# NSA sample stages of a decoder step: score rows ordered by key-value group, each group's products in a 32-column strip of TensorE, and a ring of five value buffers

## The edit

- Rows are ordered by group, then sample, then head: row 32g+4b+n. `qz` becomes one weight tile of 32 columns per group and sample, and the scores (past and window) become four products per former pair of products' place, each with 32 weight columns and an output of its own 32 PSUM partitions (32g to 32g+31).
- The value products become one per group and row tile: 32 weight columns, 64 streamed columns (that group's values alone), again in the group's own strip. Selection and window sums stay apart; the softmax division moves behind the products, and the compressed and new-token branches no longer go through PE per sample.
- Softmax: the maximum is taken per block before the choice is known, masking and exponential run in four quarters, transposes and copies follow quarter by quarter, and the copies alternate between ACT and DVE.
- Loads: `page_loader` issues four pages per turn of the hardware loop. The value ring has five buffers, two of them in memory that other stages no longer need and one in `wk`. Sample 0's values are loaded by SP during the scores. The page table is read once. Small loads (new rows, queries, gates, constants) and `wk` move from ACT's queue to POOL's; `before` is loaded ahead of `wk`.
- The result is turned by one PE transpose; no trip through HBM. `nsa_out` takes it in two halves of 64 partitions. `nsa_heads` stores the samples' rows, queries and gates by group.

The diff, cut to its core:

```diff
+def page_loader(pt, src, dst, landed, b, first, end, step=4):
+    def load(eng):
+        with eng.Fori(first // step, end // step) as p:
+            for i in range(step):
+                page = eng.value_load(pt[0:1, bass.ds(p * step + i + NPAGE * b, 1)], min_val=0, max_val=src.shape[0] - 1)
+                eng.dma_start(dst[:, bass.ds(p * step + i, 1), :], src[bass.ds(page, 1)].rearrange("o p n -> p o n")
+                              ).then_inc(landed.sem, 16)
+    return load
...
 nsa_sample_scores, sync:
+            sync.dma_start(wV0[:], io["cache_wv"][j, 0]).then_inc(v0_in.sem, 16)
+            page_loader(pt, io["cache_v"][j], V0, v0_in, 0, 0, NPAGE)(sync)
 nsa_sample_scores, tensor:
-                    for gp in range(2):
-                        mm = pe.matmul(bs[:, q, :].rearrange("p (k n) -> p k n", k=4), qz[:, gp, b, :],
-                                       pages[u][:, 4 * q:4 * q + 4, PGC + gp * P:PGC + (gp + 1) * P],
+                    for g in range(NG):
+                        mm = pe.matmul(bs[32 * g:32 * g + 32, q, :].rearrange("p (k n) -> p k n", k=4), qz[:, g, b, :],
+                                       pages[u][:, 4 * q:4 * q + 4, PGC + g // 2 * P:PGC + (g // 2 + 1) * P],
...
 nsa_sample_attend, sync:
-            sync.dma_start(pt[:], io["page_table"]).then_inc(pt_in.sem, 16)
...
+            for b in range(1, NB):
+                if b == NVS - 1:
+                    sync.wait_ge(*at("win"))
+                if b >= NVS:
+                    sync.wait_ge(*at("pv", b - NVS + 1))
+                sync.dma_start(wV[b % NVS][:], io["cache_wv"][j, b]).then_inc(v_in[b % NVS].sem, 16)
+                load_values(sync, b, 0, NPAGE if b < 3 else NPAGE // 2)
-            sync.dma_start(io["s_o"].rearrange("b (h d) -> h b d", d=HD), fin[:]).then_inc(spilled.sem, 16)
-            sync.dma_start(o[:, :], io["s_o"]).then_inc(back.sem, 16)
 nsa_sample_attend, gpsimd:
+            pool.dma_start(before[:], io["c_before"]).then_inc(before_in.sem, 16)
+            for b in range(NB):
+                pool.dma_start(wk[:, b], io["cache_wkT"][j, b].rearrange("p g t n -> p g (t n)")).then_inc(wk_in.sem, 16)
 nsa_sample_attend, tensor:
+                for g in range(NG):
+                    mm = pe.matmul(bank[32 * g:32 * g + 32, WK, :], qz[:, g, b, :], wk[:, b, g // 2, :],
+                                   start=(b == 0), stop=(b == NB - 1))
+            def product(where, col, g, weights, values, first, last):
+                return pe.matmul(bank[32 * g:32 * g + 32, where, col:col + HD], weights[:, 32 * g:32 * g + 32],
+                                 values[:, g * HD:(g + 1) * HD], start=first, stop=last)
-                    pe.matmul(y[:, 0:KVW], probT[:, k, cols], V[u][:, k, :], start=(k == 0), stop=False)
+                    for g in range(NG):
+                        if k < NPAGE:
+                            mm = product(Y + b % 2, y_of(b, 0), g, probT[:, k, :], V[u][:, k, :], k == 0, k == NPAGE - 1)
+                        else:
+                            mm = product(Y + b % 2, y_of(b, 1), g, probT[:, k, :], wV[u][:, k - NPAGE, :], ...)
 nsa_sample_attend, scalar:
+            for b in range(3, NB):
+                if b >= NVS:
+                    act.wait_ge(*at("pv", b - NVS + 1))
+                load_values(act, b, NPAGE // 2, NPAGE)
```

More of the change, by code:

```diff
@@ L2367, in load_pages @@
         def load_pages(eng, b, first, end):
[L2369 to L2373, removed]
+            page_loader(pt, io["cache_kT"][j], pages[b % 2], pg_in[b % 2], b, first, end)(eng)
         @block.sync
@@ L2569, in nsa_sample_attend, with y_of @@
         past, win = prob[:, 0:PAST], prob[:, PAST:NK * P]
+        QP = PAST // 4
+        Y_C, Y, WK = 0, 1, 7
         def at(n, c=1):
             return sg[n].sem, sg[n].at(c)
[L2574 to L2581, removed]
+        def y_of(b, window):
+            return (2 * (b // 2) + window) * HD
@@ L2718, in _ @@
             link(dve.tensor_tensor(small[:, RD], small[:, RD], gate[:, 1:3], ALU.mult))
+            for a in range(2):
+                dve.tensor_scalar(rd[:, a, :], local.own[:, :], small[:, 11 + a:12 + a], None, ALU.mult)
             link(dve.tensor_tensor(small[:, WN], small[:, RD], small[:, EN], ALU.mult))
+            dve.wait_ge(*at("cmp"))
+            link(dve.tensor_tensor(mine_c[:], bank[:, Y_C, :].rearrange("p (b d) -> p b d", d=HD),
+                                   local.own[:, :].rearrange("p (b o) -> p b o", o=1).broadcast_to([P, NB, HD]), ALU.mult))
@@ L2724, in _ @@
             for b in range(NB):
-                y = bank[0:NH, b % NYB, :]
+                y = [bank[:, Y + b % 2, y_of(b, a):y_of(b, a) + HD] for a in range(2)]
                 dve.wait_ge(*at("pv", b + 1))
-                link(dve.tensor_copy(fin[:, b, :], y[:, KVW:KVW + HD]))
-                for g in range(NG):
-                    ins = dve.scalar_tensor_tensor(out=fin[:, b, :], in0=y[:, g * HD:(g + 1) * HD], scalar=own[:, g:g + 1],
-                                                   in1=fin[:, b, :], op0=ALU.mult, op1=ALU.add)
-                    if g < NG - 1:
-                        link(ins)
@@ L2736, in _ @@
+            for e in range(2):
+                ins = dve.scalar_tensor_tensor(out=fin2[:, e, :], in0=y[1], scalar=rd[:, 1, NB - 1:NB], in1=fin[:, :],
+                                               op0=ALU.mult, op1=ALU.add)
+            ins.then_inc(sg["out"].sem, 1)
             chain.close()
-    pt_in.close(16)
     wk_in.close(16 * NB)
-    in_.close(16 * len(consts))
-    loc_in.close(32)
-    spilled.close(16)
-    back.close(16)
+    before_in.close(16)
     for u in range(NVS):
```

263 lines of the change are left out of this document (147 added, 116 removed).

## What the kernel has to compute

```python
kc, vc = compress(concat([past_cmp, rows[:, :, :2]]), ...)      # 2048 past rows -> 127 compressed keys and values
s = einsum('btgnd,bcgd->btgnc', grp(q_nope), kc) * scale
p_cmp = masked_softmax(s, ...)
o_cmp = einsum('btgnc,bcgd->btgnd', p_cmp, vc)
score = einsum('btgnc,cj->btgj', p_cmp, cmp_to_sel(n_cmp, n_slc))
top, idx = lax.top_k(score, 16)                                 # 16 of 33 blocks of 64 rows, per group
o_sel = softmax(q_rope . keys of the chosen blocks) . their values
o_win = softmax(q_rope . keys of the last 512 rows) . their values
o = g[..., 0:1] * o_cmp + g[..., 1:2] * o_sel + g[..., 2:3] * o_win
```

## The kernel as it stood

| | |
|---|---|
| median of 3 runs | 5018.4 us (5014.05 to 5019.16) |
| the profiled execution, its own time | 5018.41 us |
| its span, first to last instruction | 5016.3 us |
| PE busy | 4326.1 us, 86% of the span |
| PE clock granted, mean | 0.901 of full speed |
| NSA sample scores, layer 0 | 498.9 to 823.5 us |
| NSA sample attention, layer 0 | 823.5 to 978.0 us |

### One profiled run, no edit

One profiled execution on the slowest core, in us unless ns is written; L12 is line 12 of the kernel. 1 busy time (PEld: TensorE's weight loads), 2 busy tenths in 40 slices (PEclk: granted clock), 3 DMA queues, 4 the chain that ended last, 5 costly groups with the idle time before them and its releaser, 6 DMA issues. The chain is left out here.

```text
span 5016.3 us, 75466 instructions
## 1 busy us (share of the span) xinstructions
PE 4326.1 (86%) x29540; PEld 3748.6 (75%) x29540; DVE 1760.1 (35%) x2751; ACT 1245.0 (25%) x1990; POOL 951.2 (19%) x681
## 2 busy tenths in 40 slices
PE   8679897799989549998799986899995879967999
PEld 8564685499978438888699983799894447836999
DVE  2457001133221653343433259433214840013332
ACT  3235111033200301111333132332222531112331
POOL 0424000033210032222233100233105320001330
PEclk9769998999989758888799998899995899988999
DMA  3200653422321010000223230222331025453232
GB/s 121 97 12 1 202 168 121 145 80 92 96 72 64 34 46 1 1 1 6 83 92 98 71 92 0 72 91 94 105 111 39 2 101 165 139 161 101 90 97 86
DMA packets 181574, 407.72 MB, mean 81 GB/s; under 512 B 42580, under 2 KB 98328, under 8 KB 180224
## 3 DMA queue, kind: packets, MB, share of 16 engines
q1 hardware_dynamic: 161064, 376.11, 23.2%
q10 hardware_dynamic: 19712, 26.85, 1.6%
q0 software_dynamic: 608, 2.10, 0.1%
HBM read 388.28 MB, written 33.46 MB: 84 GB/s over the span
## 5 line engine op out<-in xcount | busy, mean ns | idle before, releaser
L252 PE MATMUL acc<-h_hi,ffn_w_lo 128*128 128x260 f32 x2816 | 798.5, 284 | 22.4 <-DVE ffn_w_lo L236 22.4
L252 PE MATMUL acc<-h_lo,ffn_w_hi 128*128 128x260 f32 x2816 | 801.1, 284 | 0.0
L252 PE MATMUL acc<-h_hi,ffn_w_hi 128*128 128x260 f32 x2816 | 797.8, 283 | 0.0
L252 PEld LDWEIGHTS acc<-h_hi,ffn_w_lo 128*128 128x128 f32 x2816 | 535.1, 190 | 25.0 <-DVE ffn_w_lo L236 25.0
L252 PEld LDWEIGHTS acc<-h_hi,ffn_w_hi 128*128 128x128 f32 x2816 | 533.9, 190 | 0.0
L252 PEld LDWEIGHTS acc<-h_lo,ffn_w_hi 128*128 128x128 f32 x2816 | 532.3, 189 | 0.0
L231 ACT ACTIVATE ffn_w_hi<-ffn_w_raw 128x1024 fp32r<-128x1024 f32 (+1 forms) x240 | 275.1, 1146 | 1029.7 <-PE acc L252 1029.7
L2432 PE MATMUL bh<-pages,cmp_w 128*128 128x256 f32 x2048 | 458.0, 383 | 45.5 <-DMA pages<-in_cache_kT 45.5
L236 DVE TENSOR_TENSOR ffn_w_lo<-ffn_w_raw,ffn_w_hi 128x1024 fp32r<-128x1024 f32 (+1 forms) x240 | 347.7, 1449 | 408.1 <-ACT ffn_w_hi L231 408.1
L2432 PEld LDWEIGHTS bh<-pages,cmp_w 128*128 128x128 f32 x2048 | 388.8, 192 | 104.2 <-DMA pages<-in_cache_kT 46.4
L252 PE MATMUL acc<-gu_lo,ffn_w_hi 128*128 128x260 f32 x1408 | 398.6, 283 | 0.0
(11 more groups left out here) (457 smaller groups left out, 8198.9 us busy)
## 6 DMA issues: line engine op xcount, KB each, us to landing
pages<-in_cache_kT SPq DMA_DIRECT2D x240, 384.0 KB, 3.8
ffn_w_raw<-in_w_gu SPq DMA_DIRECT2D x176, 512.0 KB, 3.6
ffn_w_raw<-in_w_down SPq DMA_DIRECT2D x64, 704.0 KB, 4.0
V<-in_cache_v SPq DMA_DIRECT2D x176, 128.0 KB, 2.2
oT<-in_nsa_w_in SPq DMA_DIRECT2D x20, 1024.0 KB, 5.7
out_win_sample<-in_cache_win SPq DMA_DIRECT2D x2, 8176.0 KB
w<-in_rwkv_rkv SPq DMA_DIRECT2D x24, 512.0 KB, 3.7
conv_w_raw<-in_conv_w SPq DMA_DIRECT2D x24, 512.0 KB, 3.6
```

The source lines that it names most:

```text
L252: mm = pe.matmul(out[:, a, 0:HALF], w[u][:, k, :], h[:, k0 + k, cols], start=(first and k == 0 and i == 0), stop=(last and k == kn - 1 and ...
```

## Expected

Bounds: PE in the scores, SP's page-issue loop in the attention stage. From 5018.4 us, minus 50.1 (scores), minus 96.2 (attention, two layers), plus 0.4 (`nsa_out`): 4873 us, range 4835 to 4940.

## On the chip

Change in run time: -2.7%.

The changed kernel takes 4880.8 us (median of 4 runs, 4877.6 to 4881.3) against 5017.5 us for the kernel before on the same chip (median of 4 runs, 5014.1 to 5019.2): a ratio of 0.9727, 95% interval 0.971 to 0.9744. The forecast was 4873, its range 4835 to 4940. The profiled run took 4881.25 us with a span of 4879.4.

A forecast was written before the change was run, and what follows sets the result against it.

The forecast's parts named there:

- Scores, 50.1 forecast: Selection scores: four strips side by side save 3.13 us a sample, 50.1 us over 16 samples in two layers.
- both switches: Selection scores: entering and leaving strips costs between nothing and 0.34 us a sample, taken as 0.30.
- 300 us and nobody behind them: Scores stage: POOL's 23 small loads have ample time on their queue, so they cost nothing.
- SP's queue: Attention stage: fewer SP loads and 0.18 us less per page; SP needs 96.9 us, saving 49.4 in the first layer.
- the same sequence: Layer 3's attention stage: SP again needs 96.9 us, with 8.1 behind it, saving 46.8 us.
- at most three of nine instructions go: Unrolled page loop: upper bound on the saving, 0.37 us a page; 0.18 was taken.
- What had to hide: Attention stage: softmax, window scores (about 8.6 us), `wk` and first products (near 862) stay hidden under SP's page loading.
- `nsa_out`: Output stage: one more half-height copy on ACT, 0.2 us per layer, +0.4 in all.
- The page loop got faster: Answers the rival that SP still needs 1.49 us per page in the attention stage: 4899 us, 13%.
- two strips do as well as four: Answers the rival that only two strips overlap at a time, so the scores' 50.1 us gain goes: 4937 us, 9%.
- one at a time: Rival: strips run singly, slower than before; scores cost 13.7 us a sample plus switches: 5090 us, 6%.
- weight loads that stand alone: Rival: strips' weight loads don't overlap with matmuls, 0.1 us per round in scores and last products: 4894 us, 12%.

The follow-up runs named there:

- full-width run: Two runs against the changed kernel: score products full-width again, 4930.3 us (cited for the scores); value products full-width again, 4897.1 us (cited for the narrower products).
- the runs above: POOL's 23 small loads delayed until after sample 0's first compression, against the changed kernel: 4879.6 us; two later kernels also had them late, 4814.5 and 4786.6 us.
- rolled loops: Changed kernel with the page loops rolled up again, one page per turn in place of four: 4907.0 us, ratio 0.9775.
- with three queues: Changed kernel with the attention stage's value pages spread over the SP, ACT and POOL queues: 4833.3 us, ratio 0.9632.

## Review

### Why the prediction was right

The mechanism held in each part that was costed; the 8 us between 4873 and 4881 are sizes.

*Scores, 50.1 forecast.* A sample gains 3.10 (full-width run) where 3.13 stood; the strips overlap fully (3.57 us for 32 passes that would need 13.7, a factor of 3.8), and of the 6.86 - 3.10 = 3.76 us that are left, 3.43 are the eight rounds and 0.33 both switches (0.30). Across the stages 47.3 of the 50.1 arrive: 22.3 in layer 0 (498.84 to 801.18 in place of 498.97 to 823.57) and 25.1 in layer 3 (4013.32 to 4314.37 in place of 4083.96 to 4410.07). One term was costed at nothing, "300 us and nobody behind them": POOL's small loads have the first pages beside them. The first compression starts 1.7 us later in layer 0 and 0.9 in layer 3, and the small loads cost 1.1 and 1.4 by the runs above. The compression of sample 0 itself, which the change doesn't touch, took 0.8 us longer than before in layer 0 (30.25 against 29.41) and 1.0 less in layer 3 (29.39 against 30.40); over the runs it lies between 29.2 and 30.7. So it is luck that layer 3 gives all that was forecast.

*SP's queue.* Forecast 21.3 and 10.8 per sample, measured 20.9 to 21.6 and 10.5 to 11.8; the saving per page is 0.20 (rolled loops) where 0.18 was taken between 0 and 0.37. SP's instructions in the trace show where it comes from: from one turn of the loop to the next, with an addition and a branch between, 0.30 us pass (849.54 to 849.84), and between two pages of the same turn 0.04 (847.02 to 847.06). That is 0.26 us in three pages of four. In layer 0 SP needed 97.4 us (801.18 to 898.56; 889.38 + 9.18) against 96.9, then 1.9 until the last sample's first pass (2.2), 5.0 for its products (4.3) and 2.3 behind them (1.6): 106.6 against 105.0. Behind SP's last page there are now 9.3 us, where the kernel before had 18.2, from the end of this row of its SP queue (959.72) to 977.96:

```profile
948.95 10.77 SPq L2580 DMA_DIRECT2D V<-in_cache_v  x8
```

So of layer 0's gain of 47.7 us, 38.8 lie in SP's queue and 9.0 behind it. The narrower products account for 5.8 of these (full-width run); neither the trip through HBM nor the softmax in quarters was undone by itself. The clock was as taken: 160 passes took 4.50 us at a granted clock of 0.50 (1.2 GHz), and the last sample's stretch, 5.0 us, had the same. PE's stops under "issue" were no term of the sum. That they cost next to nothing here is luck too: all but 0.2 us of layer 0's 5.4 fell in samples ahead of the last, where PE had to wait for values anyway.

*Layer 3* is the term that was mis-sized: the text let it run "the same sequence", and there SP needed 102.05 us (4314.37 to 4406.82 + 9.60). The page loop's line in both stages, layer 0 above and layer 3 below (duration in ns, first and last start):

```profile
L2360 SPq ALU_OP  x6: 33/33/41, 857.8 to 866.0; - x6
...
L2360 SPq ALU_OP  x50: 32/33/41, 4316.8 to 4416.0; - x50
```

Unrolling removed the loop's arithmetic, but in layer 3 most pages bring one more address operation: 44 more, some 0.08 us each with the gap around it, about 3.4 of the 4.7 us between the layers; why they need it stays open. The bound "at most three of nine instructions go" had room for it; the value was taken for both layers alike. So attention gave 47.7 and 41.9 in place of 49.4 and 46.8.

*What had to hide* did: first products 35.8 us after the stage's start (38.4), window scores 8.64 (8.6), and PE's wait for `wk` ended at 821.06, 19.9 us after the stage's start, where 870 in the old kernel's times meant 46. *`nsa_out`* got its second half-height copy, 0.63 us for both halves where the earlier trace rows has 0.20: 0.4 in each layer, twice what was forecast (+0.4 for both).

*The rivals.* The page loop got faster, two strips do as well as four in the scores, and one at a time would have been seen as 13.7 us. For weight loads that stand alone there was the rule of the Trainium skill, "TensorE: Matmul & The Clock Gate", Part 3, that a weight load overlaps with matmuls in flight only where its row group differs. The trace differs: 32 loads on the same 128 rows, 0.11 us each, lie within the 3.57 us beside their passes, and the measurement decides. The earlier trace rows had shown it before the change: 208.06 us of loads, of tiles of 127 or 128 rows, within 258.10 us in which the matmuls left no gap.

### What to carry to other kernels

A queue that issues one descriptor list after another is a resource like an engine: the period between two of its issues, compared with what PE and the DMA engines are busy, showed the bound here, and what was taken off that queue counted in full until PE's instructions became the next bound. Narrow products side by side pay where PE's columns are the limit; issue them strip by strip in turn, and where they are short choose the number of strips that keeps the instructions few. A part of a change can be free and useless at once (the ring of five, as long as SP sets the pace), and only undoing it alone tells. A wait of a microsecond that two traces show differently is to be compared with how it differs between like runs first.

### What the runs showed of the hardware

PE's own instructions can be its bound. In the value products, at 15 ns a pass (128 passes in 1.99 us, line at 837.02), PE stopped only at borders of 128 passes, which with their weight loads are 256 instructions: in layer 0 at five of ten such borders in the changed kernel, where PE often waits for values, and with three queues at nine of ten. With three queues, the instruction queue moved 0.18 MB in 11 packets of some 16 KB. The Trainium skill, "Runtime: NRT & Kernel Launch", section on instruction fetch mechanics, has the same blocks (16 KiB, 256 instructions) and calls the cost of a crossing mostly hidden. It is hidden in the scores, where a sample's 182 passes take 33.8 us, 128 of them some 24, and PE is busy without a break, and not in the value products, where 128 passes last 2 us at full clock and the stops up to 2.0, or 4.6 with three queues. From the end of one stop to the end of the next, 128 passes on, it is 4.4 to 6.6 us with three queues, and 3.5 and 3.8 at the last two, behind 870, when the pages have landed (stops of 1.5 and 1.8); that the transfers are what delays the instructions was not tried by itself.

Strips overlap only as far as their order lets them: four in turn ran 3.8 times as fast as 32 passes of 0.429 us one after another (13.7 us), eight passes in a row to each strip 1.6 times (13.7 / 8.79).
